# Hybrid attention and pooling step in split single precision: the adaLN gate as running sums on VectorE, and the second head pair's keys and queries as the third and fourth tile

## The chip, the cores and the metric

The kernel runs on 1 core of one Trainium2 chip. The metric is device microseconds (us) for one launch, from the first to the last instruction with what lies around them; lower is better. Before the change it takes 1430.79 us (median of 3 runs, 1429.45 to 1431.9).

## What is computed

One layer of a streaming encoder, for a prompt of 2048 tokens and a sample of 64 tokens with 128 cached ones, everything in float32:

```
m = silu(c) @ w_ada + b_ada                    # 1024 x 3072
shift, scale, gate = split(m, 3)
h = rmsnorm(x, g) * (1 + scale) + shift
p = h @ w_in                                   # q, k, v, attention gate, forget gate, pool input u, pool gate
attn = forgetting attention over 8 heads of 64 (scores plus a difference of summed log forget gates)
pool = trailing mean over 2/4/8/16 tokens minus the token, times w_pool, times pool_scale
z = concat(attn * silu(ag), pool * silu(pg))
y = rmsnorm(x + gate * (z @ w_out), final_g)
```

The third of the modulation that the change is about is `gate`: 2 rows (prompt and sample) of 1024, a product of the two conditioning vectors with columns 2048 to 3071 of `w_ada`. It is used only in the last stage. The keys, the values, the log forget gates and the pool tails are outputs too.

## The kernel before

The program is written by hand, engine by engine, with semaphores. Three stages follow each other: `stage_project`, `stage_attend`, `stage_out`. A float32 product is made of three matmuls over rounded parts: high weights by high data, low weights by high data, high weights by low data.

**The start of `stage_project`.** SP loads columns 0 to 2047 of `w_ada` in 8 slabs, and TensorE (PE) makes shift and scale from them (L563). Then comes the value loop over 17 tiles of 128 tokens: ACT squares and normalizes a tile, PE transposes it (L529), DVE modulates it (L823), ACT rounds it (`hhi`, L682), POOL takes the low part (`hlo`, L510), and PE makes the values and the forget gate from it (`value`, L552, 48 matmuls). `hhi` and `hlo` of all tokens stay in SBUF. The gate's third stands inside this loop: SP has loaded columns 2048 to 3071 of `w_ada` (`graw`, L409, 4 MB) behind the others, and before the fourth token tile (`GATE_AT = 3`) PE makes `gate()` (L537): 16 matmuls with 2 output rows and 512 columns. DVE adds the bias (L917), SP stores the two rows (L418).

**The tiles of `stage_project`.** `TILE_ORDER` lists 20 tiles of 128 output columns each: K and Q of head pair 0, then U and PG of the four pool groups, then Q and K of pairs 1 to 3, then the four AG tiles. Each tile has 5 chunks of tokens (512, 512, 512, 288, 288). In this text tiles count from 0, and chunk 2.1 is the second chunk of tile 2. `project_events()` writes one list of events, and each engine walks through it in that order and does its part of each event:

- `weights` n+1 stands at the start of tile n. SP loads the slice (`load_weights`, L377, one buffer `wraw`), ACT rounds it (L706), POOL takes the low part (L514). PE needs both parts at the first chunk of tile n+1.
- `chunk`: PE makes 24 matmuls (L597 to L599) into one of 5 accumulators. ACT and DVE empty it. For K and Q, ACT writes `ohi` (L780) and DVE `olo` (L959), two buffers each, and SP stores both in the next chunk's event (L386, L387). ACT writes `ohi` of a chunk only when the store of the one two before it has landed. For K, ACT first copies the chunk to `of` (L761, semaphore `kf_ok`).
- `k_rows`, in the event after each K chunk: PE transposes that copy (L630), DVE moves it to SBUF (L992), SP stores it (L465).

An engine is never ahead of itself in that list. Two places matter below. ACT rounds the weights of the next tile before it empties the first chunk of the present one. PE has the `k_rows` of a K chunk between the next two chunks:

```
                elif kind == "k_rows":
                    pe.wait_ge(kf_ok, K_CHUNKS.index(x.i) + 1)
```

At the end of tile 0, SP also issues 22 small DMAs of the summed log forget gates (L447 to L459), ahead of the weights of tile 2. Tile 1 is Q of pair 0 before and after. Tile 2 is U of group 0 before.

## Time and profile before

| | |
|---|---|
| runs | 1430.79 us median of 3 (1429.45 to 1431.9) |
| the profiled execution's own time | 1433.23 us |
| its span | 1431.5 us |
| PE busy in the span | 1298.6 us (91%) |
| DVE, ACT, POOL busy | 716.8 us (50%), 569.9 us (40%), 179.6 us (13%) |
| mean granted TensorE clock | 0.945 |
| value loop on PE | from about 49 us to 175 us |
| the 20 tiles on PE | from about 175 us to 666 us |

The profile is of one execution. A timeline row gives the start from the span's start, the duration, the engine, the line, the operation with output and inputs, and in brackets how long the engine was idle before it and what released it. A window row gives the busy time of each engine in a stretch. PEclk is the granted clock as a share of 2.4 GHz. A busy PE is not a PE at its peak, since matmuls are pipelined and their ends are modelled: the distance between starts tells more.

### The profile page before, as it was taken

How to read it: one execution, taken by the hardware profiler on the slowest of the kernel's cores; microseconds unless marked ns; L12 is line 12 of the kernel's file. 1: busy time of each engine (PE TensorE's matmuls, PEld its weight loads, DVE VectorE, ACT ScalarE, POOL GpSimd, SP SyncE). 2: the span in 40 equal slices, each digit the busy share in tenths (PEclk: the TensorE clock that was granted, in tenths of full speed). 3: DMA queues.
4: the chain of work that ended last, by engine and by line, in shares of the span. 5: the costliest groups of instructions: out<-in, count | busy, mean ns of one | idle time of the engine just before them, and what ended most of it. 6: DMA issues, size and time to landing. Idle time of an engine off the chain costs nothing. (4 is left out here: it accounts for less than half of the span.)

```text
span 1431.5 us, 19348 instructions
## 1 busy us (share of the span) xinstructions
PE 1298.6 (91%) x7007; PEld 1049.6 (73%) x7007; DVE 716.8 (50%) x1973; ACT 569.9 (40%) x1158; POOL 179.6 (13%) x196
## 2 busy tenths in 40 slices
PE   7899999999999999995699989999999991599996
PEld 1779988888888888885576676767767671488884
DVE  1646433244461111000588877888788881334434
ACT  3546411212112121111477676776777670211111
POOL 1213301101001010100000230131032023000000
PEclk9899999999999999998599999999999995799998
DMA  9636344112213434223913655739456413756662
GB/s 365 232 118 195 141 140 127 60 46 76 87 46 126 155 123 142 88 68 97 199 21 57 105 96 122 136 70 173 82 100 105 94 31 104 251 162 192 206 191 88
DMA packets 159644, 179.51 MB, mean 125 GB/s; under 512 B 34073, under 2 KB 123533, under 8 KB 154878
## 3 DMA queue, kind: packets, MB, share of 16 engines
q1 hardware_dynamic: 153294, 155.21, 42.0%
q10 hardware_dynamic: 5824, 21.50, 4.5%
q8 instruction: 56, 0.92, 0.3%
q0 software_dynamic: 432, 1.57, 0.3%
q14 instruction: 38, 0.31, 0.1%
HBM read 111.55 MB, written 66.69 MB: 125 GB/s over the span
## 5 line engine op out<-in xcount | busy, mean ns | idle before, releaser
L597 PE MATMUL prj_acc<-prj_hhi,til_whi 128*128 128x512 f32 (+1 forms) x800 | 286.5, 358 | 0.0
L599 PE MATMUL prj_acc<-prj_hlo,til_whi 128*128 128x512 f32 (+1 forms) x800 | 284.1, 355 | 0.0
L598 PE MATMUL prj_acc<-prj_hhi,til_wlo 128*128 128x512 f32 (+1 forms) x800 | 284.1, 355 | 0.0
L1386 ACT ACTIVATE att_whi<-att_tps 128x512 fp32r<-128x512 f32 x336 | 169.2, 516 | 118.8 <-PE att_tps L1352 116.0
L1416 DVE TENSOR_TENSOR att_wlo<-att_tps,att_whi 128x512 fp32r<-128x512 f32 x336 | 189.9, 584 | 32.1 <-ACT att_whi L1386 31.8
L1406 DVE TENSOR_SCALAR_CACHE_REDUCE att_wx<-att_sps 128x512 f32<-128x512 f32 x192 | 113.4, 619 | 131.0 <-PE att_sps L1337 127.0
L1336 PE MATMUL att_sps<-att_ka,att_qa 128*128 128x512 f32 (+4 forms) x328 | 153.3, 467 | 25.6 <-DMA att_kb<-scratch_fkd 23.7
L599 PEld LDWEIGHTS prj_acc<-prj_hlo,til_whi 128*128 128x128 f32 x800 | 150.8, 189 | 21.4
L597 PEld LDWEIGHTS prj_acc<-prj_hhi,til_whi 128*128 128x128 f32 x800 | 150.8, 189 | 20.9
L598 PEld LDWEIGHTS prj_acc<-prj_hhi,til_wlo 128*128 128x128 f32 x800 | 150.9, 189 | 20.7
L1524 PE MATMUL fin_acc<-fin_whi,fin_zh 128*128 128x512 f32 (+1 forms) x272 | 106.8, 393 | 45.1 <-DMA fin_zl<-scratch_z 45.1
L1364 PE MATMUL att_ops<-att_whi,att_vt 128*128 128x512 f32 x336 | 140.2, 418 | 0.0
L1352 PE MATMUL att_tps<-keep_ident,att_wx 128*128 128x128 f32 x672 | 118.1, 297 | 12.1 <-ACT att_wx L1380 7.4
L1337 PE MATMUL att_sps<-att_kb,att_qb 68*128 68x512 f32 (+4 forms) x328 | 126.9, 387 | 0.0
L1364 PE MATMUL att_ops<-att_wlo,att_vt 128*128 128x512 f32 x336 | 124.3, 371 | 0.0
L1352 PEld LDWEIGHTS att_tps<-keep_ident,att_wx 128*128 128x128 f32 x672 | 84.5, 151 | 43.9 <-issue 23.4
L1380 ACT ACTIVATE att_wx<-att_wx,att_nm 128x1024 f32<-128x1024 f32 (+1 forms) x96 | 99.0, 1033 | 29.5 <-DVE att_nm L1411 29.5
L1525 PE MATMUL fin_acc<-fin_wlo,fin_zh 128*128 128x512 f32 (+1 forms) x272 | 106.6, 392 | 0.0
L1526 PE MATMUL fin_acc<-fin_whi,fin_zl 128*128 128x512 f32 (+1 forms) x272 | 106.4, 391 | 0.0
L959 DVE SCALAR_TENSOR_TENSOR til_olo<-prj_acc,til_ohi 128x512 fp32r<-128x512 f32 (+1 forms) x40 | 23.8, 597 | 155.0 <-ACT til_ohi L780 155.0
L1336 PEld LDWEIGHTS att_sps<-att_ka,att_qa 128*128 128x128 f32 (+1 forms) x328 | 67.5, 206 | 45.3 <-DMA att_kb<-scratch_fkd 23.9
L514 POOL TENSOR_TENSOR til_wlo<-til_wraw,til_whi 128x1024 fp32r<-128x1024 f32 x20 | 48.1, 2406 | 408.7 <-ACT til_whi L706 408.7
(182 smaller groups left out, 1915.5 us busy)
## 6 DMA issues: line engine op xcount, KB each, us to landing
til_wraw<-in_w_in SPq DMA_DIRECT2D x20, 512.0 KB, 4.2
att_ka<-scratch_k SPq DMA_DIRECT2D x16, 560.0 KB
scratch_v<-val_vs SPq DMA_DIRECT2D x17, 512.0 KB, 4.4
att_qa<-scratch_q SPq DMA_DIRECT2D x16, 528.0 KB
val_xt<-in_x_prompt ACTq DMA_DIRECT2D x16, 512.0 KB, 4.4
ini_al<-in_w_ada SPq DMA_DIRECT2D x8, 1024.0 KB, 15.7
fin_zh<-scratch_z SPq DMA_DIRECT2D x16, 512.0 KB, 4.4
fin_zl<-scratch_z SPq DMA_DIRECT2D x16, 512.0 KB, 5.8
```

The lines of the kernel that those rows point to most:

```text
L597: pe.matmul(out, w[0][:, k, :], hhi[:, k, cs], start=(k == 0), stop=False)
L598: pe.matmul(out, w[1][:, k, :], hhi[:, k, cs], start=False, stop=False)
L599: mm = pe.matmul(out, w[0][:, k, :], hlo[:, k, cs], start=False, stop=(k == KT - 1))
L1336: pe.matmul(bank[0:x.m, 0:x.n], qa[e][:, q], ka[e][:, k], start=True, stop=False)
L1337: mm = pe.matmul(bank[0:x.m, 0:x.n], qb[e][:, q], kb[e][:, k], start=False, stop=not x.last)
L1352: mm = pe.transpose(bank[:, t * P:(t + 1) * P], weights(st, 4 * st.c + t)[:, x.w0:x.w0 + P], keep["ident"][:, :])
L1364: mm = pe.matmul(bank[:, x.skip:x.width], vt[e][0:x.keys, x.tile, :], part[b][0:x.keys, x.skip:x.width], start=(x.first and part is whi), ...
L1386: act.activation(whi[x.i % W_RING][0:x.keys, x.skip:x.width], tps[x.i % T_RING][0:x.keys, x.skip:x.width], ACT.Copy).then_inc(hi_ok, 1)
L1406: dve.tensor_scalar(weights(st, x.row)[0:x.m, x.w0:x.w0 + x.n], sps[x.i % S_RING][0:x.m, 0:x.n], 1.0, None, ALU.mult, ALU.max, accum_out=t ...
L1416: dve.tensor_tensor(wlo[b][0:x.keys, x.skip:x.width], tps[x.i % T_RING][0:x.keys, x.skip:x.width], raw(whi[b][0:x.keys, x.skip:x.width]), ...
L1524: pe.matmul(out, zh[b][:, k, 0:n], whi[:, k, cols], start=(k == 0), stop=False)
L1525: pe.matmul(out, zh[b][:, k, 0:n], wlo[:, k, cols], start=False, stop=False)
```

## The change

The product on PE in the value loop goes, and with it the 4 MB load. In its place:

- 8 slabs of 128 rows of the gate's columns are loaded one at a time into two buffers `gw` (event `gate_in`). Slabs 0 and 1 are issued at the end of tile 0, slab k+2 after DVE is done with slab k.
- DVE keeps two running sums `gs` of 128x1024, one per conditioning vector (event `gate`, k from 0 to 7): slab k times its column of the silu, added to the sum. One slab per chunk: slabs 0 to 4 in the chunks of tile 1, slabs 5 to 7 in the first three of tile 2.
- In tile 3, PE sums over the partitions with 4 matmuls against a matrix `pick` of zeros and ones (event `gate_sum`), DVE adds the bias, SP stores the rows. POOL makes `pick` with 3 memsets at the start.
- `gw` and `gs` lie where `u`, `dhi` and `dlo` lie later. ACT waits for the gate's store before it writes `u` of group 0.
- `TILE_ORDER` starts with K, Q of pair 0 and K, Q of pair 1. The U and PG tiles follow, two places later than before. Pairs 2 and 3 keep their place behind them, and the AG tiles theirs.

```diff
-TILE_ORDER = ([("K", 0), ("Q", 0)] + [(kind, g) for g in range(GROUPS) for kind in ("U", "PG")]
-              + [(kind, g) for g in range(1, PAIRS) for kind in ("Q", "K")] + [("AG", g) for g in range(PAIRS)])
+TILE_ORDER = ([(kind, g) for g in range(2) for kind in ("K", "Q")] + [(kind, g) for g in range(GROUPS) for kind in ("U", "PG")]
+              + [(kind, g) for g in range(2, PAIRS) for kind in ("Q", "K")] + [("AG", g) for g in range(PAIRS)])
...
+    gates = {(0, 4): [("gate_in", 0), ("gate_in", 1)], (2, 3): [("gate_bias", 0)], (3, 0): [("gate_sum", 0), ("gate_sum", 1)]}
+    for k in range(KT):
+        gates[1 + k // NCH, k % NCH] = [("gate", k)] + ([("gate_in", k + 2)] if k + 2 < KT else [])
...
+            ev += gates.get((t.n, c), [])
...
 # SP
-            for k in range(0, KT, 2):
-                sp.dma_start(graw[:, k:k + 2, :], wada[:, k:k + 2, 2 * D:]).then_inc(g_in, 16)
...
+                elif kind == "gate_in":
+                    if x >= 2:
+                        sp.wait_ge(ga_ok, 2 * (x - 1))
+                    sp.dma_start(gw[:, x % 2, :], wada[:, x, 2 * D:]).then_inc(g_in[x % 2], 16)
+                elif kind == "gate_bias":
+                    sp.wait_ge(ga_ok, 2 * (KT - 1))
+                    sp.dma_start(gate_b, io["b_ada"][:, 2 * D:].partition_broadcast(2)).then_inc(gb_in, 16)
...
 # PE
-            def gate():
-                pe.wait_ge(g_in, 64)
-                pe.wait_ge(hf_ok, KT * (GATE_AT + 1))
-                for n in range(2):
-                    for k in range(KT):
-                        mm = pe.matmul(xps[GATE_SLOT][0:2, n * 512:(n + 1) * 512], pair[:, k, :], graw[:, k, n * 512:(n + 1) * 512],
-                                       start=(k == 0), stop=(k == KT - 1))
-                mm.then_inc(g_full, 1)
...
+                elif kind == "gate_sum":
+                    pe.wait_ge(pick_ok, 3)
+                    pe.wait_ge(ga_ok, 2 * KT)
+                    for w in range(2):
+                        mm = pe.matmul(bank[0:2, :], pick[:, 2 * w:2 * w + 2], gs[:, w, x * 512:(x + 1) * 512],
+                                       start=(w == 0), stop=(w == 1))
+                    mm.then_inc(m_done, 1)
...
 # ACT
-                        if x.c == 0 and t.g >= 1:
+                        if x.c == 0 and t.g == 0:
+                            act.wait_ge(g_out, 16)
+                        elif x.c == 0:
                             act.wait_ge(d_ok, NP * t.g)
...
 # DVE
+                elif kind == "gate":
+                    dve.wait_ge(g_in[x % 2], 16 * (x // 2 + 1))
+                    for w in range(2):
+                        if x == 0:
+                            ins = dve.tensor_scalar(gs[:, w, :], gw[:, 0, :], pair[:, 0, w:w + 1], None, ALU.mult)
+                        else:
+                            dve.wait_ge(ga_ok, 2 * x - 1 + w)
+                            ins = dve.scalar_tensor_tensor(out=gs[:, w, :], in0=gw[:, x % 2, :], scalar=pair[:, x, w:w + 1],
+                                                           in1=gs[:, w, :], op0=ALU.mult, op1=ALU.add)
+                        ins.then_inc(ga_ok, 1)
```

How the change moves the instructions is shown at two places. The first is the SP queue, from the weights of tile 2 to the weights of tile 3. `til_wraw` is a weight slice, `gat_gw` a slab of the gate's columns, `scratch_k` and `scratch_q` are stores of chunks. Before:

```order
L377 DMA til_wraw<-in_w_in 128x8x128
L386 DMA scratch_k<-til_ohi 128x288
L387 DMA scratch_k<-til_olo 128x288
L465 DMA out_k_prompt<-til_row 128x128
L465 DMA out_k_prompt<-til_row 96x128
L465 DMA out_k_sample<-til_row 64x128
L386 DMA scratch_q<-til_ohi 128x512
L387 DMA scratch_q<-til_olo 128x512
L386 DMA scratch_q<-til_ohi 128x512
L387 DMA scratch_q<-til_olo 128x512
L386 DMA scratch_q<-til_ohi 128x512
L387 DMA scratch_q<-til_olo 128x512
L386 DMA scratch_q<-til_ohi 128x288
L387 DMA scratch_q<-til_olo 128x288
L377 DMA til_wraw<-in_w_in 128x8x128
```

And now:

```order
L457 DMA gat_gw<-in_w_ada 128x1024 x2
L378 DMA til_wraw<-in_w_in 128x8x128
L387 DMA scratch_k<-til_ohi 128x288
L388 DMA scratch_k<-til_olo 128x288
L469 DMA out_k_prompt<-til_row 128x128
L469 DMA out_k_prompt<-til_row 96x128
L469 DMA out_k_sample<-til_row 64x128
L457 DMA gat_gw<-in_w_ada 128x1024
L387 DMA scratch_q<-til_ohi 128x512
L388 DMA scratch_q<-til_olo 128x512
L457 DMA gat_gw<-in_w_ada 128x1024
L387 DMA scratch_q<-til_ohi 128x512
L388 DMA scratch_q<-til_olo 128x512
L457 DMA gat_gw<-in_w_ada 128x1024
L387 DMA scratch_q<-til_ohi 128x512
L388 DMA scratch_q<-til_olo 128x512
L457 DMA gat_gw<-in_w_ada 128x1024
L387 DMA scratch_q<-til_ohi 128x288
L388 DMA scratch_q<-til_olo 128x288
L457 DMA gat_gw<-in_w_ada 128x1024
L378 DMA til_wraw<-in_w_in 128x8x128
L387 DMA scratch_q<-til_ohi 128x288
```

Two slabs stand ahead of the weights of tile 2, and one slab ahead of each store of tile 1 and of the weights of tile 3. Each of these five slabs waits until DVE has added the slab two before it.

The second is ACT, from the weights of tile 2 on (`til_whi`), through tile 1 (`til_ohi`), to the weights of tile 3 and the chunks of tile 2. Before:

```order
L706 ACTIVATE til_whi<-til_wraw 128x1024
L780 ACTIVATE til_ohi<-prj_acc 128x512 x3
L780 ACTIVATE til_ohi<-prj_acc 128x288 x2
L706 ACTIVATE til_whi<-til_wraw 128x1024
L774 ACTIVATE til_u<-prj_acc 128x512 x3
L774 ACTIVATE til_u<-prj_acc 128x288
L774 ACTIVATE til_u<-prj_acc 128x224
L774 ACTIVATE til_u<-prj_acc 128x64
```

And now:

```order
L704 ACTIVATE til_whi<-til_wraw 128x1024
L780 ACTIVATE til_ohi<-prj_acc 128x512 x3
L780 ACTIVATE til_ohi<-prj_acc 128x288 x2
L704 ACTIVATE til_whi<-til_wraw 128x1024
L759 ACTIVATE til_of<-prj_acc 128x512
L780 ACTIVATE til_ohi<-prj_acc 128x512
L759 ACTIVATE til_of<-prj_acc 128x512
L780 ACTIVATE til_ohi<-prj_acc 128x512
L759 ACTIVATE til_of<-prj_acc 128x512
L780 ACTIVATE til_ohi<-prj_acc 128x512
```

Tile 2 is a K tile now: behind the weights of tile 3 stand the copies `til_of`, on which PE's transposes wait.

## Rows read from the trace of the kernel before

**Rows 1.** windows of two stretches: us, busy (x instructions) by engine, PEclk, DMA share, GB/s.

```profile
72.00:108.00 36.00, 36.00 (x229) 25.86 (x227) 15.44 (x56) 15.15 (x26) 7.14 (x3) 1.00 0.40 119
251.00:287.00 36.00, 36.00 (x184) 30.75 (x184) 10.64 (x21) 9.40 (x15) 4.82 (x2) 1.00 0.18 59
```

**Rows 2.** waits of PE from 0 to 660 us: who for whom, total, times, longest.

```profile
PE vps_vps L552 <- POOL prj_hlo L510: 1.8, 1, 1.8
PE prj_mps L606 <- DMA til_of<-in_cache_k: 1.8, 1, 1.8
```

**Rows 3.** timeline of PE around the gate's product: start us, us, what.

```profile
70.61 13.89 PE L537 MATMUL vps_xps<-ini_ah,prj_silu 128*2 128x512 f32 x32
84.44 1.09 PE L529 MATMUL vps_xps<-keep_ident,val_xn 128*128 128x128 f32 x8
```

**Rows 4.** timeline of POOL in the value loop, a row per token tile.

```profile
67.83 2.40 POOL L510 TENSOR_TENSOR prj_hlo<-val_hf,prj_hhi 128x1024 fp32r<-128x1024 f32 x1 [4.25 <-ACT prj_hhi L682]
74.45 2.35 POOL L510 TENSOR_TENSOR prj_hlo<-val_hf,prj_hhi 128x1024 fp32r<-128x1024 f32 x1 [4.23 <-ACT prj_hhi L682]
```

**Rows 5.** timeline of ACT: tile 1 and the start of tile 2.

```profile
222.12 1.06 ACT L706 ACTIVATE til_whi<-til_wraw 128x1024 fp32r<-128x1024 f32 x1 [15.05 <-DMA til_wraw<-in_w_in]
223.09 1.07 ACT L780 ACTIVATE til_ohi<-prj_acc 128x512 fp32r<-128x512 f32 x2
229.45 0.60 ACT L780 ACTIVATE til_ohi<-prj_acc 128x512 fp32r<-128x512 f32 x1 [5.29 <-DMA scratch_q<-til_olo]
232.37 0.41 ACT L780 ACTIVATE til_ohi<-prj_acc 128x288 fp32r<-128x288 f32 x1 [2.32 <-DMA scratch_q<-til_olo]
...
238.73 1.06 ACT L706 ACTIVATE til_whi<-til_wraw 128x1024 fp32r<-128x1024 f32 x1 [4.72 <-DMA til_wraw<-in_w_in]
239.70 0.58 ACT L774 ACTIVATE til_u<-prj_acc 128x512 f32<-128x512 f32 x1
```

**Rows 6.** timeline of DVE: tile 1.

```profile
223.70 0.69 DVE L959 SCALAR_TENSOR_TENSOR til_olo<-prj_acc,til_ohi 128x512 fp32r<-128x512 f32 x1 [14.85 <-ACT til_ohi L780]
...
224.90 0.67 DVE L959 SCALAR_TENSOR_TENSOR til_olo<-prj_acc,til_ohi 128x512 fp32r<-128x512 f32 x1
...
234.05 0.46 DVE L959 SCALAR_TENSOR_TENSOR til_olo<-prj_acc,til_ohi 128x288 fp32r<-128x288 f32 x1 [0.78 <-ACT til_ohi L780]
```

**Rows 7.** timeline of the SP queue: tile 1.

```profile
226.38 0.58 SPq L386 DMA_DIRECT2D scratch_q<-til_ohi  x1
227.01 0.44 SPq L387 DMA_DIRECT2D scratch_q<-til_olo  x1
...
227.98 0.45 SPq L387 DMA_DIRECT2D scratch_q<-til_olo  x1
```

**Rows 8.** windows, columns as in rows 1: the data of two stores.

```profile
228.00:230.00 2.00, 2.00 (x17) 2.00 (x16) 0.00 (x0) 0.55 (x1) 0.00 (x0) 1.00 1.04 384
```

**Rows 9.** by line: DVE instructions like the added ones, ns min/median/max.

```profile
L1574 DVE SCALAR_TENSOR_TENSOR fin_o<-fin_y,fin_st,fin_fg x17: 1277/1285/1286, 1259.2 to 1426.8; 128x1024 f32<-128x1024 f32 x16, 64x1024 f32<-64x1024 f32 x1
...
L874 DVE CAST til_dhi<-til_sb x10: 185/426/429, 243.8 to 374.7; 128x512 fp32r<-128x512 f32 x8, 128x64 fp32r<-128x64 f32 x2
```

**Rows 10.** line L377, the weight slices: issue to landing.

```profile
DMA to landing us min/median/max: 3.9/4.2/5.3
```

**Rows 11.** timeline of PE: first matmuls of chunks 2.1 and 2.2.

```profile
235.42 0.39 PE L597 MATMUL prj_acc<-prj_hhi,til_whi 128*128 128x512 f32 x1
...
241.01 0.40 PE L597 MATMUL prj_acc<-prj_hhi,til_whi 128*128 128x512 f32 x1
```

**Rows 12.** chain that ended last, in time: PE after its 45 us wait.

```profile
1231.58 0.79 PE fin_acc L1524
...
1235.66 0.24 PE fin_acc L1524
```

**Rows 13.** DVE and POOL at once: both engines' timelines.

```profile
240.52 2.31 DVE L861 TENSOR_TENSOR til_sa<-til_u 128x526 f32<-128x526 f32 x1
...
239.87 2.40 POOL L514 TENSOR_TENSOR til_wlo<-til_wraw,til_whi 128x1024 fp32r<-128x1024 f32 x1 [14.20 <-ACT til_whi L706]
```

More of the change, by code:

```diff
@@ L144, in chunk_in @@
     return lambda kind, x: kind == "chunk" and x.tile.kind in kinds
[L147 removed]
+M_USES = uses(lambda kind, x: kind in ("cache", "state", "f_sum", "f_turn", "k_rows", "mix", "tails", "gate_sum"), M_RING)
 F_EV = {}
@@ L200, in stage_project @@
         tri = s.sb("tri", [P, P])
+        pick = s.sb("pick", [P, 4])
         with Scope(nc, "val") as a:
@@ L230, in stage_project @@
             gsc = b.sb("gsc", [P, T])
+            with Scope(nc, "gat") as g:
+                gw = g.sb("gw", [P, 2, D])
+                gs = g.sb("gs", [P, 2, D])
+            u = b.sb("u", [P, U_ALL])
+            dhi = [b.sb(f"dhi{n}", [P, 512], F32R) for n in range(D_RING)]
+            dlo = [b.sb(f"dlo{n}", [P, 512], F32R) for n in range(D_RING)]
             sa = b.sb("sa", [P, HIST + 512])
             sb_ = b.sb("sb", [P, HIST + 512])
-            dhi = [b.sb(f"dhi{n}", [P, 512], F32R) for n in range(D_RING)]
-            dlo = [b.sb(f"dlo{n}", [P, 512], F32R) for n in range(D_RING)]
         with Scope(nc, "vps") as a:
@@ L252, in stage_project @@
         x_in = [s.sem(f"x_in{n}") for n in range(2)]
+        g_in = [s.sem(f"g_in{n}") for n in range(2)]
         v_out = [s.sem(f"v_out{n}") for n in range(2)]
@@ L284, in token_rows @@
             return io[f"{name}_prompt"][0, 0, t * P:(t + 1) * P] if t < NQ else io[f"{name}_sample"][0, 0]
-        def turn_slot(t):
-            return t % 2 if t < GATE_AT + 2 else (t + 1) % 2
         def v_slot(t):
@@ L459, in _ @@
                         sp.dma_start(dram["fkd"][r, :, DEC:DEC + PAST], src).then_inc(f_out, 16)
+                elif kind == "gate_in":
[5 more added lines that the diff above has]
+                    sp.dma_start(gate_b, io["b_ada"][:, 2 * D:].partition_broadcast(2)).then_inc(gb_in, 16)
+                elif kind == "gate_sum" and x == 1:
+                    m_wait(sp, m_free, ("gate_sum", 1), 1)
+                    sp.dma_start(dram["gate"][:, :], grow).then_inc(g_out, 16)
                 elif kind == "k_rows":
@@ L503, in _ @@
             pool.memset(fx[:, :, :], 0.0).then_inc(fill, 1)
+            pool.memset(pick[:, :], 0.0).then_inc(pick_ok, 1)
+            pool.wait_ge(pick_ok, 1)
+            pool.memset(pick[:, 0:1], 1.0).then_inc(pick_ok, 1)
+            pool.memset(pick[:, 3:4], 1.0).then_inc(pick_ok, 1)
             for g, w in enumerate(WINDOWS):
@@ L519, in turn @@
             def turn(t):
-                n, b = rows_of(t), turn_slot(t)
+                n, b = rows_of(t), t % 2
                 pe.wait_ge(xn_ok, t + 1)
-                if t == GATE_AT + 2:
-                    pe.wait_ge(hf_ok, KT * t)
-                elif t == GATE_AT + 3:
-                    pe.wait_ge(g_ok, 2)
-                elif t >= 2:
+                if t >= 2:
                     pe.wait_ge(hf_ok, KT * (t - 1))
@@ L820, in modulate @@
                     dve.wait_ge(lo_ok, t - 1)
-                src = xps[turn_slot(t)]
+                src = xps[t % 2]
                 for k in range(KT):
@@ L911, in _ @@
             for t in range(NT):
-                if t == GATE_AT:
-                    dve.wait_ge(g_full, 1)
-                    dve.wait_ge(gb_in, 16)
-                    for n in range(2):
-                        cs = slice(n * 512, (n + 1) * 512)
-                        dve.tensor_tensor(grow[:, cs], xps[GATE_SLOT][0:2, cs], gate_b[:, cs], ALU.add).then_inc(g_ok, 1)
                 if t + 4 < NT:
@@ L982, in _ @@
                         last.then_inc(m_free if n else f_part, 1)
+                elif kind == "gate":
[8 more added lines that the diff above has]
+                        ins.then_inc(ga_ok, 1)
+                elif kind == "gate_sum":
+                    m_wait(dve, m_done, ("gate_sum", x), 1)
+                    dve.wait_ge(gb_in, 16)
+                    cs = slice(x * 512, (x + 1) * 512)
+                    dve.tensor_tensor(grow[:, cs], mps[M_USES["gate_sum", x].slot][0:2, :], gate_b[:, cs], ALU.add).then_inc(m_free, 1)
                 elif kind == "k_rows":
```

25 lines of the change are left out of this document (5 added, 20 removed).

## The prediction

> **What bounds the kernel now.** I read four views, in this order. The windows say who is full: in the value loop and among the tiles PE is busy 36.00 us of 36.00 at full clock, while DVE has 15 and 11 us of work, ACT 15 and 9 [rows 1]. So what PE is spared there comes off the time, unless PE then waits. The waits of PE say where it waits before 660 us: behind the start, 1.8 us for the first `hlo` and 1.8 us for a load at the tiles' first chunk [rows 2]; among the tiles never. The timelines of ACT, DVE and the SP queue in tile 1 say how near the others are to letting PE wait. There the reader is to see a stretch that runs late. The weights of tile 2 land only at 222.12, behind the 22 small DMAs, and ACT has idled 15.05 us for them [rows 5]. PE has run ahead into its five accumulators, so that all of tile 1 is emptied in a hurry after that. The change adds work for DVE and the DMA queue in just this stretch.
>
> Clock times below are those of the trace of before. In the changed kernel all of them come 13.8 us earlier, which changes no distance.
>
> **1. The product in the value loop goes.** PE's 32 passes start at 70.61 and the next work at 84.44 [rows 3]: -13.8 us. All of it is on the path, if the others keep up without this pause. They do. The low part for the fourth token tile starts at 67.83 and takes 2.40 us, so it is there at 70.2; PE would want it after the transposes, at 71.7. The next one ends at 76.8 and is wanted 6.6 us after the first, at 78.3 [rows 4]. The 4 MB that are not loaded there and DVE's two additions were hidden; they give nothing. If POOL were late instead, PE would wait the difference, which these rows put below zero.
>
> **2. The sum over partitions in tile 3.** 4 matmuls of 2x512, two passes each like the 32 for 16 above: 8 x 13.83/32 = +3.5 us, all on PE. DVE's two additions, the bias load and the store lie beside some 20 us of PE work before group 0's `u`. If DVE were late with slab 7, PE would wait here too. By the chain below that slab is added some 6 us before.
>
> **3. The running sums on DVE.** Slabs 1 to 7 need two instructions like L1574, 1.285 us: 2.6 us a slab. Slab 0 has one input and stays in SBUF, as the cast L874: 0.185 us for 64 columns and 0.426 for 512 make 0.54 ns a column and 0.70 us for 1024, so 1.4 us [rows 9]. By itself this fits in a chunk of 5.6 us (from 235.42 to 241.01 for 24 matmuls [rows 11]). What matters is the chain that it lengthens.
>
> **4. The weights of tile 3.** SP issues them behind slab 6, which waits until DVE has added slab 4. That stands behind `olo` of the last chunk of tile 1. Step by step:
>
> - The weights of tile 2 have two slabs of 512 KB ahead of them. At 384 GB/s [rows 8] that is 2.8 us: they land at 222.1 + 2.8 = 224.9.
> - DVE starts the second `olo` 2.8 us after ACT's start on the weights (222.12 to 224.90) [rows 5, 6]. Now slab 0 takes that place: 227.7 to 229.1.
> - SP then issues slab 2 and the store of chunk 1.0. How long that store takes behind a slab no row shows. The first store of the pair at 226.38 had little ahead of it: `olo` issued at 227.01 had landed at 229.45, or 2.4 us. The second had 512 KB ahead: issued at 227.98, landed at 232.37, 4.4 us [rows 5, 7]. With the 1.05 us to issue the slab and the first half, the ends are 3.5 and 5.4 us. I take 5.4, since the second store also had 512 KB ahead.
> - 229.1 + 5.4 = 234.5: ACT writes `ohi` of chunk 1.2, DVE `olo`, 1.3 us together. Slab 2: 235.8 to 238.4.
> - The store of chunk 1.2 lands at 243.8. `ohi` and `olo` of the short chunk 1.4 take 0.85 us, slab 4 takes 2.6: 247.2.
> - SP issues slab 6 and 0.4 us later the weights of tile 3. They take 4.2 us in the median, 5.3 at most [rows 10], and 1.4 for the slab ahead: 253.2. Before, they were there at 238.73.
> - ACT rounds them and copies chunk 2.0: 0.97 + 0.58 us [rows 5]. `kf_ok` comes at 254.8.
>
> PE comes to the transposes of chunk 2.0 when chunk 2.1 is done, at 241.01 [rows 11]. It waits 13.8 us. Queued behind this wait are chunk 2.2 and all that follows; nothing else of PE's can go ahead. Before, tile 2 was a U tile without transposes, and ACT at 238.73 was in time. Lower end: the slabs delay the first weights by no more than the 0.9 us of their issue, stores take 3.5 us, the last weights 4.2 us with nothing for the slab: 223.0, 227.2, 234.6, 241.5, landing at 246.1, a wait of 6.7 us. Upper end: the weights at their slowest, 1.0 us more, and DVE held up by POOL. DVE took 2.31 us for an addition with 526 columns, of which 1.75 lay under a POOL instruction [rows 13], and slab 0 would start while POOL works on the weights of tile 2, to 228.5: 0.8 us more. That makes 15.6 us.
>
> The Trainium skill (page GPSIMD Engine Reference, section Key points) says that GpSimd shares its SBUF interfaces with VectorE and contends with its instructions in a 2-port mode or with two SBUF inputs. The trace agrees, with the 2.31 us above. All 16 added instructions are of these kinds, but only slab 0 meets POOL on the chain, so the rule makes 0.8 us here.
>
> **5. The clock after the wait.** After a long wait PE starts at half clock: from 1231.58 to 1235.66 it starts 9 matmuls, and full speed would take 9 x 0.233 = 2.1 us [rows 11, 12]. +2.0 us. How long the half clock lasts after a shorter wait these rows don't show; the ends 1.5 and 2.5 are an estimate, a quarter to each side.
>
> **6. The new order otherwise.** U, PG and the first `z` stores come two tiles later, with the same neighbours. Tile 1's later `ohi` and `olo` stay inside the five accumulators: chunk 2.2 needs chunk 1.2 emptied at 235.8, and would start at 241. Nothing. The weights of tile 2 are ready at 224.9 + 1.1 + 2.4 = 228.4, and PE wants them at 229.8. That cover is 1.4 us. If it goes, PE waits there and the later wait shrinks by the same. POOL's 3 memsets lie in 40 us of idle time: nothing. The end of the stage and the two stages behind it are untouched.
>
> **The sum.** -13.8 + 3.5 + 13.8 + 2.0 = +5.5 us against the profiled execution's 1433.2, which is 2.4 above the median; against the median 1430.8 it gives **1436.3 us**. The ends: -13.8 + 3.5 + 6.7 + 1.5 = -2.1 (1428.7), and -13.8 + 3.5 + 15.6 + 2.5 = +7.8 (1438.6). A measurement of this kernel can tell about 0.2%, 2.9 us, from no change: 1427.9 to 1433.7.
>
> **The rivals.**
>
> *A. The wait is there but short, and the change comes out even.* The stores and weights land as if nothing were ahead of them, the low end above, or half way. For it: 2.4 us is what an undisturbed store took, and the DMA share is only 0.40 in the windows. Against it: the store behind another took 4.4 us, and the new stretch has a slab ahead of each. Half way (wait 10.3, clock 2.0) gives +2.0: 1432.8. So A covers 1428.7 to 1433.7.
> The Trainium skill (page DMA: Bandwidth & Descriptors, section Anatomy of one DMA, for the GpSimd path) gives 2.0 us plus bytes over 436 GB/s. For a slab and a store, 1 MB, that is an estimate of 4.4 us from the first issue where I take 5.4, and for slab and weights 4.4 where I take 6.0. By it the wait would be 3.6 us shorter: 1432.7. The trace speaks against it: 512 KB of weights took 4.2 us, where the page gives 3.2.
>
> *B. No wait, faster.* ACT must be done with chunk 2.0's copy by 241.0, so the weights must land by 239.4 and slab 4 be added by about 235. That needs tile 1 not to run late at all: its last chunk ends at 229.8 (5.6 before 235.42), and `ohi`, `olo` and slab 4 take 3.5. It decides for this if the weights of tile 2 come 7 us earlier than in the trace. For it: in all later K tiles the weights are early enough, and PE never waits. Against it: the 22 DMAs are still there. Time: -10.3, 1420.5.
>
> *C. PE does not gain in the value loop.* If the pause let POOL and ACT catch up, removing it moves a wait behind it; all 13.8 us would come back: +19, 1450. Against it are rows 4 and 1.
>
> *D. The change is not what it says.* The instructions' order shows that the 32 passes are gone and the slabs are there. No chance of its own.
>
> **How the numbers follow.** The chain gives the wait in every row I can find, and only its size is open: 0.60 for the forecast, slower by over 2.9 us, own range 1433.7 to 1439. A has 0.27, all within 0.2%. B has 0.11, faster. C has 0.02. So faster 0.11, same 0.27, slower 0.62. The range from 1428.7 to 1439.0 leaves out B, C and little else.
>
> **What would show it.** In the profile after: no L537-like passes in the value loop and its next stretch 13.8 us earlier; 8 passes of `gat_gs` of 3.5 us in all; among PE's waits one new one, before the transposes of `til_of`, 7 to 16 us long, from about 227 (241.0 less 13.8); ACT's rounding of the weights of tile 3 released by their DMA, near 239 (253 less 13.8); PEclk near half for 4 us after it. I am wrong if that wait is missing, if it is under 10 us (then the landings were too long in my chain), or if PE waits in the value loop.

## The result, and the profile after

The changed kernel takes 1436.53 us (median of 16 runs, 1431.99 to 1444.6), the kernel before 1430.63 in the same rounds (16 runs, 1426.86 to 1434.59): a ratio of 1.0045, 95% interval 1.0030 to 1.0061. It is slower by 6.4 us. The profiled execution took 1443.56 us with a span of 1441.8, 7 us above the median, so its own end is no measure; its stretch up to the end of the tiles is.

PE's waits from 150 to 720 us, beside those of [rows 2]: engine, line, who for whom, total, times, longest.

```profile
PE prj_mps L623 <- ACT til_of L759: 12.5, 1, 12.5
```

One new wait, at the place that the prediction names. PE's timeline shows it, and below it the sum over partitions (start us, us, what, idle before):

```profile
169.83 0.66 PE L599 MATMUL prj_mps<-keep_ident,til_of 128*128 128x128 f32 x4 [1.63 <-DMA til_of<-in_cache_k]
...
240.53 1.08 PE L623 MATMUL prj_mps<-keep_ident,til_of 128*128 128x128 f32 x4 [12.52 <-ACT til_of L759]
...
262.79 3.59 PE L629 MATMUL prj_mps<-gat_gs,prj_pick 128*2 128x512 f32 x8
266.31 0.50 PE L590 MATMUL prj_acc<-prj_hhi,til_whi 128*128 128x512 f32 x1
```

The first row stands at 183.11 us in the trace of before, so the value loop gave 13.28 us between these two executions. In the other versions below in which the product is gone tile 0 starts between 161.6 and 163.0 us, so this number is good to some 0.7 us. The wait ended when ACT had copied chunk 2.0, and ACT had waited for the weights of tile 3. ACT's timeline, which answers to [rows 5]:

```profile
210.52 1.06 ACT L704 ACTIVATE til_whi<-til_wraw 128x1024 fp32r<-128x1024 f32 x1 [16.70 <-DMA til_wraw<-in_w_in]
211.49 1.07 ACT L780 ACTIVATE til_ohi<-prj_acc 128x512 fp32r<-128x512 f32 x2
220.80 0.60 ACT L780 ACTIVATE til_ohi<-prj_acc 128x512 fp32r<-128x512 f32 x1 [8.24 <-DMA scratch_q<-til_olo]
...
230.03 0.41 ACT L780 ACTIVATE til_ohi<-prj_acc 128x288 fp32r<-128x288 f32 x1 [5.35 <-DMA scratch_q<-til_olo]
238.85 1.06 ACT L704 ACTIVATE til_whi<-til_wraw 128x1024 fp32r<-128x1024 f32 x1 [8.41 <-DMA til_wraw<-in_w_in]
239.81 0.58 ACT L759 ACTIVATE til_of<-prj_acc 128x512 f32<-128x512 f32 x1
```

DVE's timeline has the links between, slab 0 and slab 4 (compare [rows 6]):

```profile
213.30 1.97 DVE L981 TENSOR_SCALAR gat_gs<-gat_gw,prj_silu 128x1024 f32<-128x1024 f32 x2
...
230.47 0.46 DVE L953 SCALAR_TENSOR_TENSOR til_olo<-prj_acc,til_ohi 128x288 fp32r<-128x288 f32 x1 [2.91 <-ACT til_ohi L780]
230.84 2.47 DVE L984 SCALAR_TENSOR_TENSOR gat_gs<-gat_gw,prj_silu,gat_gs 128x1024 f32<-128x1024 f32 x2
```

And the SP queue what follows the end of each sum (compare [rows 7]):

```profile
215.30 0.35 SPq L457 DMA_DIRECT2D gat_gw<-in_w_ada  x1
215.70 0.43 SPq L387 DMA_DIRECT2D scratch_q<-til_ohi  x1
...
233.34 0.33 SPq L457 DMA_DIRECT2D gat_gw<-in_w_ada  x1
233.72 0.43 SPq L378 DMA_DIRECT2D til_wraw<-in_w_in  x1
```

Slab 0 is added at 215.3; at 215.30 SP issues slab 2 and only then the store of chunk 1.0, whose `olo` DVE had finished before it began the sum. The store lands at 220.80 and lets ACT go on with chunk 1.2. The same happens to chunk 1.2's store, and at 233.3 to the weights of tile 3.

The clock behind the wait, by windows (columns as in [rows 1]; the number before the DMA share is the granted clock):

```profile
229.00:231.00 2.00, 0.00 (x0) 0.00 (x0) 0.53 (x2) 0.41 (x1) 0.00 (x0) 1.00 1.01 331
231.00:233.00 2.00, 0.00 (x0) 0.00 (x0) 2.00 (x2) 0.00 (x0) 0.00 (x0) 0.89 0.38 136
233.00:240.00 7.00, 0.00 (x0) 0.00 (x0) 0.31 (x1) 1.15 (x2) 0.02 (x1) 0.50 0.65 192
...
244.00:246.00 2.00, 2.00 (x6) 1.61 (x5) 2.00 (x4) 0.00 (x0) 0.00 (x0) 0.50 0.45 33
246.00:248.00 2.00, 2.00 (x9) 1.57 (x9) 2.00 (x2) 0.00 (x0) 0.00 (x0) 0.95 0.63 220
```

It falls from 2.4 to 1.2 GHz while PE is idle, and PE works at 1.2 GHz from 240.5 to about 246.

The starts of each tile's first matmul on PE give a ledger. A tile is counted from its own first matmul to that of the next one; the last column is PE's last matmul of the tiles.

| us | tile 0 starts | tile 2 (K1) takes | tile 3 (Q1) takes | tiles end |
|---|---|---|---|---|
| before | 175.6 | (a U tile) | (a PG tile) | 664.8 |
| new order alone | 175.9 | 24.7 | 23.5 | 665.0 |
| change | 162.3 | 40.0 | 27.3 | 671.9 |

Against the new order alone the change starts 13.6 us sooner, loses 15.4 in tile 2 and 3.8 in tile 3, and ends the tiles 6.9 us later. The 1.3 us between these numbers are spread over the other tiles. They are no part of the wait: from the start of tile 4 to the end of the tiles PE takes 387.9 us here and 386.8 with the new order alone, and 387.9 too in the version below with one slab alone. Why, these runs don't show. The medians differ by 4.9 us (1431.6 and 1436.5), those of the change and the kernel before by 6.4 in the same rounds, so the two stages behind gave nothing back that can be told from the scatter.

### The profile page after: what moved, and what is told of

Same layout as the page of the kernel before. It is cut to its first block and busy times, and to the rows that moved or that the text cites. A ratio compares the mean times of both kernels' runs of the same rounds, so it can differ in the third digit from the quotient of the medians.

```text
span 1441.8 us, 19332 instructions
## 1 busy us (share of the span) xinstructions
PE 1293.1 (90%) x6983; PEld 1048.9 (73%) x6983; DVE 733.7 (51%) x1989; ACT 569.2 (39%) x1158; POOL 179.6 (12%) x199
## 5 line engine op out<-in xcount | busy, mean ns | idle before, releaser
L1425 DVE TENSOR_TENSOR att_wlo<-att_tps,att_whi 128x512 fp32r<-128x512 f32 x336 | 189.8, 584 | 32.1 <-ACT att_whi L1395 30.6
L1345 PEld LDWEIGHTS att_sps<-att_ka,att_qa 128*128 128x128 f32 (+1 forms) x328 | 67.5, 206 | 45.5 <-DMA att_kb<-scratch_fkd 24.3
```

The source lines that it names most:

```text
L1345: pe.matmul(bank[0:x.m, 0:x.n], qa[e][:, q], ka[e][:, k], start=True, stop=False)
L1425: dve.tensor_tensor(wlo[b][0:x.keys, x.skip:x.width], tps[x.i % T_RING][0:x.keys, x.skip:x.width], raw(whi[b][0:x.keys, x.skip:x.width]), ...
```

## The experiments

Tiles count from 0 and chunk 2.1 is tile 2's chunk 1, as before. Each ratio is against the kernel before on the same chip, with its 95% interval; diffs are against the changed kernel if nothing else is said.

My theory: SP, whose queue is in order, holds each store, and at last the weights of tile 3, behind a wait for DVE's sum, and each link of that chain lets the next start later. The rivals: the new tile order alone costs the time; the 4 MB of slabs crowd the DMA engines; DVE's 20 us of sums are too much for this stretch.

**The order alone** (the kernel before, with one edit).

```diff
-TILE_ORDER = ([("K", 0), ("Q", 0)] + [(kind, g) for g in range(GROUPS) for kind in ("U", "PG")]
-              + [(kind, g) for g in range(1, PAIRS) for kind in ("Q", "K")] + [("AG", g) for g in range(PAIRS)])
+TILE_ORDER = ([(kind, g) for g in range(2) for kind in ("K", "Q")] + [(kind, g) for g in range(GROUPS) for kind in ("U", "PG")]
+              + [(kind, g) for g in range(2, PAIRS) for kind in ("Q", "K")] + [("AG", g) for g in range(PAIRS)])
```

> The kernel before with the new tile order alone: the gate's product stays in the value loop, K of pair 1 is tile 2. Theory 1 (the chain of slabs, stores and sums makes the weights of tile 3 late): without slabs they land as before, near 238.7, the copy of chunk 2.0 is done near 240.3, and PE, ready at 241.0, does not wait. Time as before, 1430.6 within 3 us. Rival (the order in itself is the loss, since a K tile so early meets late weights): PE waits most of the 12.5 us before the transposes of chunk 2.0, and the time is some 1440 to 1445. Rival 3 (the slabs' bytes alone): as theory 1.

1431.63 us, ratio 1.0005 (0.9986 to 1.0024), and no wait of PE among the tiles. The order is not the cause.

**The sums six chunks later**, away from the stretch behind the small DMAs.

```diff
+    gates = {(2, 0): [("gate_in", 0), ("gate_in", 1)]}
     for k in range(KT):
-        gates[1 + k // NCH, k % NCH] = [("gate", k)] + ([("gate_in", k + 2)] if k + 2 < KT else [])
+        gates[divmod(2 * NCH + 1 + k, NCH)] = [("gate", k)] + ([("gate_in", k + 2)] if k + 2 < KT else [])
+    gates[3, 3] = gates[3, 3] + [("gate_bias", 0)]
+    gates[3, 4] = [("gate_sum", 0), ("gate_sum", 1)]
```

> The change with the eight sums eleven chunks in instead of five: slabs 0 and 1 are issued in chunk 2.0 behind the weights of tile 3, the sums are in chunks 2.1 to 3.3, the sum over partitions after chunk 3.4. Theory 1: tile 1, which runs late, has no slabs any more, so the weights of tile 3 land some 13 us earlier and PE's wait of 12.5 us and the half clock behind it (2.8 us) are gone, to within 1 us. Time 1436.5 - 15.3 = 1421 (1419 to 1424), faster than both kernels. Rival (eight slabs of DVE work and 4 MB crowd out the K tiles wherever they stand): the wait moves to tile 2 or 3, 5 us or more, and the time is over 1427.

1430.82 us, ratio 1.0016 (0.9997 to 1.0036): a miss. The wait at the transposes is gone (tile 2 takes 24.7 us), and another stands in tile 3. Waits of PE:

```profile
PE prj_mps L631 <- DVE gat_gs L986: 6.7, 1, 6.7
```

It is the same chain moved: the weights of tile 4 were issued at 248.88 behind slab 6 and landed at 254.14, so ACT and DVE were late with tile 3, and with them slab 7: its sum ended at 272.04, and PE had been ready at 265.5. So it is not only the stretch behind the small DMAs that can't bear it.

**The weights of tile 3 ahead of slab 6.**

```diff
+    gates[1, 4] = [("gate", 4)]
+    gates[2, 0] = [("gate_in", 6)] + gates[2, 0]
```

> The change with slab 6 issued behind the weights of tile 3 instead of ahead of them. Theory 1: the weights now wait only for the sum of slab 3 (227.6 in the trace after), not of slab 4 (233.3). They are issued near 229 instead of 233.7, the wait falls by 4.5 to 5 us to about 7.7, and the time to 1431 to 1432.5. Rival (the bytes of the slabs ahead in the queue make them late): only the 1.4 us of one slab are gained, 1435.

1433.92 us, ratio 1.0023 (1.0005 to 1.0042); the wait is 9.3 us, between the two expectations. The weights were issued at 229.42, 4.3 us sooner and near the 229 expected, but they took 5.8 us to land where the changed kernel's took 5.1. Taking slab 6 and its wait from in front of the weights shortens the wait by 3.2 us. The rest is made further ahead in the chain.

**Weights of tile 2 and slabs 0 and 1 ahead of the 22 small DMAs.**

```diff
 elif kind == "f_turn":
+    load_weights(sp, 2)
+    for n in range(2):
+        sp.dma_start(gw[:, n, :], wada[:, n, 2 * D:]).then_inc(g_in[n], 16)
```

> The change with the weights of tile 2 and slabs 0 and 1 issued ahead of the small DMAs of the log forget gates. Theory 1 (the chain starts late because tile 1 does): ACT has the weights of tile 2 at the start of tile 1, chunk 1.0 is emptied at once, the sum of slab 0 is done near 206 instead of 215.3, slab 4 near 222 to 225 instead of 233.3. PE's wait falls from 12.5 to 0 to 4 us, time 1422 to 1427. Rival (lateness at the start of tile 1 does not matter, the pace of store, split and sum does): the wait stays over 8 us, time over 1432.

1434.96 us, ratio 1.0035 (1.0018 to 1.0052), the wait 10.5 us: a miss. The weights of tile 2 landed at 195.16, 15 us sooner, and slab 0 was added by 200.1, but those of tile 3 landed only 4.2 us sooner, at 234.70. Of these 4.2 us the wait shows 2.0, since in this execution PE came to it 2 us sooner too. In the trace of the change PE ran at 1.2 GHz from about 171 to 174.5 us, in tile 0; in this one the granted clock is 1.00 there. ACT's `ohi` of chunk 1.1 now waited until 209.15 for the store of chunk 0.4, which SP could issue only at 206.74, behind the small DMAs. With two `ohi` and `olo` buffers, a late store holds the split as well as late weights do.

**The slabs on POOL's queue.** SP loses all waits for sums.

```diff
-elif kind == "gate_in":
-    if x >= 2:
-        sp.wait_ge(ga_ok, 2 * (x - 1))
-    sp.dma_start(gw[:, x % 2, :], wada[:, x, 2 * D:]).then_inc(g_in[x % 2], 16)
...
+slabs = {2: (0, 1, 2, 3), 3: (4, 5, 6, 7)}
 for t in TILES:
+    for x in slabs.get(t.n, ()):
+        if x == 0:
...
+        if x >= 2:
+            pool.wait_ge(ga_ok, 2 * (x - 1))
+        pool.dma_start(gw[:, x % 2, :], wada[:, x, 2 * D:]).then_inc(g_in[x % 2], 16)
     pool.wait_ge(wt_hi, t.n + 1)
```

> The eight slabs are issued by POOL (from its own queue, between the low halves of the weights) in place of SP, so SP never waits for a running sum and the stores and weights are behind no slab on its queue. If the wait at tile 2's transposes is SP's, because its stores and the weights of tile 3 stand behind waits for the sums, it falls from 12.5 us to 0 to 4 us and the kernel runs in 1420 to 1425 us. If it comes from the 4 MB of slabs on the DMA engines, whichever queue carries them, the wait stays at 8 us or more and the time at 1430 to 1436 us. The small DMAs still hold the stores until 205 us, as they did with the new order alone, which had no wait.

1429.13 us, ratio 0.9971 (0.9952 to 0.9990): the first version faster than before, though short of the 1420 to 1425 expected. The wait at the transposes doesn't show, and the weights of tile 3 arrive 8.2 us sooner than in the changed kernel. ACT's timeline:

```profile
221.17 0.41 ACT L786 ACTIVATE til_ohi<-prj_acc 128x288 fp32r<-128x288 f32 x1 [0.69 <-DMA scratch_q<-til_olo]
224.00 0.41 ACT L786 ACTIVATE til_ohi<-prj_acc 128x288 fp32r<-128x288 f32 x1 [2.42 <-DMA scratch_q<-til_olo]
230.61 1.06 ACT L710 ACTIVATE til_whi<-til_wraw 128x1024 fp32r<-128x1024 f32 x1 [6.20 <-DMA til_wraw<-in_w_in]
```

With chunk 2.0 copied at 232.2, PE on its old schedule (228.0) would still have waited some 4 us for it. It came later, since it had a new wait, for POOL, at the start of tile 2. First PE's waits, then POOL's timeline:

```profile
PE prj_acc L596 <- POOL til_wlo L528: 4.5, 1, 4.5
```

```profile
213.61 0.53 POOL L526 DMA_DIRECT2D gat_gw<-in_w_ada  x1 [37.74 <-DVE gat_gs L987]
216.60 0.53 POOL L526 DMA_DIRECT2D gat_gw<-in_w_ada  x1 [2.46 <-DVE gat_gs L990]
217.15 2.35 POOL L528 TENSOR_TENSOR til_wlo<-til_wraw,til_whi 128x1024 fp32r<-128x1024 f32 x1
```

The low half of tile 2's weights could have started at about 210.3 (ACT begins the high half at 209.14, and in the changed kernel POOL follows 1.1 us later). It stood behind POOL's own waits for the sums of slabs 0 and 1: the mistake of the change, made again on another engine.

**The sums narrowed** (the slabs whole).

```diff
-    ins = dve.scalar_tensor_tensor(out=gs[:, w, :], in0=gw[:, x % 2, :], scalar=pair[:, x, w:w + 1],
-                                   in1=gs[:, w, :], op0=ALU.mult, op1=ALU.add)
+    ins = dve.scalar_tensor_tensor(out=gs[:, w, 0:16], in0=gw[:, x % 2, 0:16], scalar=pair[:, x, w:w + 1],
+                                   in1=gs[:, w, 0:16], op0=ALU.mult, op1=ALU.add)
```

> Slabs 1 to 7 are loaded whole, and every wait and semaphore of the sums stays, but VectorE adds 16 of their 1024 columns (the gate is left uncomputed in the other columns but for slab 0's part). If VectorE's 2.5 us a slab is part of the chain of stores and slabs, as my prediction had it (three slabs between the weights of tile 2 and those of tile 3), the wait shrinks by 6 to 8 us, to 4 to 7 us, and the time to about 1426 to 1429 us. If the chain is made of DMA times alone (slab after slab and store after slab), the wait stays at 10 us or more.

1433.9 us, ratio 1.0011 (0.9993 to 1.0029), the wait 9.7 us, 2.8 shorter. Neither theory's number, and the first one's was wrongly worked out: it counts three sums, but slab 0's stays whole in this edit, so only those of slabs 2 and 4 shrink, from 2.47 to 0.37 us each, 4.2 us in all. The chain did shorten by about that at first, though the weights of tile 2 came 0.7 us later than in the changed kernel: `ohi` of chunk 1.4 at 228.29 and the weights issued at 229.88, where the changed kernel has 230.03 and 233.72. Then they took 6.1 us to land instead of 5.1. Part of what DVE spared was spent in the transfers.

**The slabs narrowed** (the sums whole).

```diff
+    n = D if x < 2 else 16
-    sp.dma_start(gw[:, x % 2, :], wada[:, x, 2 * D:])
+    sp.dma_start(gw[:, x % 2, 0:n], wada[:, x, 2 * D:2 * D + n])
```

> Slabs 2 to 7 load 16 of 1024 columns (8 KB in place of 512 KB); all waits, semaphores and VectorE's full-width sums stay (the gate's other columns are built from slabs 0 and 1 over and over). If the stores' 5 us and the slabs' 4.2 us, both on queues full of slab bytes, are what stretches the chain, stores land in 2 to 3 us and the wait shrinks by 6 us or more, to under 6.5 us, at 1424 to 1429 us. If the order of waits on SP and VectorE's sums alone make it, the wait stays at 9 us or more.

1433.23 us, ratio 1.0009 (0.9989 to 1.0029), the wait 8.7 us, 3.8 shorter, just outside both expectations. The store behind slab 2 landed 2.9 us after its issue (216.21 to 219.09) where it took 5.1 before, so bytes matter. But with 3 MB gone, more than two thirds of the wait is still there.

**One slab alone**, the ceiling.

```diff
-    for k in range(KT):
-        gates[1 + k // NCH, k % NCH] = [("gate", k)] + ([("gate_in", k + 2)] if k + 2 < KT else [])
+    gates[0, 4] = [("gate_in", 0)]
+    gates[1, 0] = [("gate", 0)]
...
-                    pe.wait_ge(ga_ok, 2 * KT)
+                    pe.wait_ge(ga_ok, 2)
```

> Only slab 0 is loaded and summed (the other seven parts of the gate are left out); the sum over partitions, the bias and the store stay. It is the ceiling of the change: the product gone from the value loop (13.3 us in the profile of the change) and no chain behind it. Every theory expects no wait at the transposes; with the 13.3 us kept to the end and 3.5 to 4 us given for the sum over partitions the time is 1420 to 1422 us. If the stages behind give part of the 13.3 us back even without the sums, it is 1424 us or more.

1422.02 us (4 runs), ratio 0.9924 (0.9896 to 0.9952), no wait among the tiles, which end at 655.9. Against the new order alone that is 9.2 us sooner: about what the value loop gave less the sum over partitions. The idea of the change is sound, and its chain costs all of the gain and more.

**POOL's queue, with the low halves of the weights ahead** (the diff is against the first version with POOL's queue).

```diff
-slabs = {2: (0, 1, 2, 3), 3: (4, 5, 6, 7)}
+slabs = {2: (0, 1), 3: (2, 3, 4, 5, 6), 4: (7,)}
```

> The slabs stay on POOL's queue, but POOL takes the low half of tile 2's weights before it waits for slab 0's sum, and that of tile 3 before the last slab. With all slabs ahead of them tile 2 began 4.5 us late, and PE ran at half clock behind that. If POOL's order made those 4.5 us, PE waits nowhere among the tiles, tile 2 takes 24 to 25 us, and the kernel runs in 1421 to 1424 us, as with one slab alone (1422.0 us): all of the chain's cost is then the order on the queues. If the bytes of the slabs or VectorE's sums still hold something (the transposes of the third tile again), a wait of 3 us or more shows there and the time is 1426 us or more.

1426.34 us, ratio 0.9982 (0.9962 to 1.0002). The wait for POOL is gone, and a wait of 3.3 us shows at the transposes, the rest that the run with the slabs first had hidden behind its wait for POOL: the weights of tile 3 are there at 230.15, as in that one (230.61). So the 1421 to 1424 us expected did not come; the other expectation did, a wait of 3 us or more and 1426 us. By the ratios, and by PE's time from the start of tile 0 to the end of the tiles (499.4 and 499.6 us), this version is no faster than the one before it. POOL's queue takes 9.2 us off the wait of 12.5, and is not enough for all of it.

**Still on SP, each slab behind the store.**

```diff
-        gates[1 + k // NCH, k % NCH] = [("gate", k)] + ([("gate_in", k + 2)] if k + 2 < KT else [])
+        gates[1 + k // NCH, k % NCH] = ([("gate_in", k + 1)] if 1 <= k < KT - 1 else []) + [("gate", k)]
```

> The slabs stay on SP. Only their place moves: slab k + 2 is issued one chunk later, so SP issues the store of a chunk first and waits for the sum that VectorE makes behind that chunk's low half only then. If the wait comes from SP holding each store behind the sum of the same chunk, stores are issued 2.5 us or more earlier each, in pairs where they are late, and the wait at the transposes falls from 12.5 us to 6 us or less: 1424 to 1430 us. If it is enough for the wait that slabs, stores and weights share SP's queue, each slab now comes later to its sum and the wait stays at 9 us or more, 1433 to 1437 us.

1432.19 us, ratio 1.0015 (0.9996 to 1.0035), the wait 7.3 us. It lies between the two expectations. Of the 5.2 us that it takes off, the stores can't have all: slab 6 now stands behind the weights of tile 3 too, the edit of the third experiment, which was worth 3.2 by itself. If the two add up, that leaves 2.0 us for letting each store go before the wait for the sum. The weights of tile 3 were issued at 227.67, 6.1 us sooner than in the changed kernel, and took 6.7 us to land in place of 5.1. With the slabs off SP's queue 4 more went, down to 3.3.

**Four slabs in DVE's idle stretch**, on POOL's queue (the diff is against the first version with it).

```diff
+    gates = {(0, 4): [("gate", k) for k in range(4)], (2, 0): [("gate_bias", 0)], (2, 2): [("gate_sum", 0), ("gate_sum", 1)]}
+    for k in range(4, KT):
+        gates[1, k - 3] = [("gate", k)]
...
-slabs = {2: (0, 1, 2, 3), 3: (4, 5, 6, 7)}
+slabs = {2: (0, 1, 2, 3, 4, 5), 3: (6, 7)}
```

> As with POOL's queue, and slabs 0 to 3 are summed in the stretch in which VectorE is idle while SP issues the small DMAs (195 to 210 us in the profile of the change), slabs 4 to 7 at chunks 1 to 4 of tile 1, with the sum over partitions in tile 2. If the sums fit there, they are done by 230 us, no wait for them or for the weights of tile 3 shows, and the time is that of the run beside it, 1421 to 1424 us. If slabs 2 to 5 on POOL in front of the low half of tile 2's weights are late again (slab 3's sum is to be done by 207 us), tile 2 starts late by 2 to 5 us: 1425 to 1430 us.

1427.25 us, ratio 0.9988 (0.9967 to 1.0008), a wait of 2.2 us at the transposes. The low half of tile 2's weights was not late and the first sums fitted, so the second expectation has the time right for the wrong reason. ACT had the weights of tile 2 at 210.03, 48.2 us after the start of tile 0; with the new order alone it had them after 45.8. From there to the landing of tile 3's weights it took 18.1 us, with the new order alone 14.9. So slabs on another queue, none of them ahead of anything on SP's, still go with later landings there.

**The small DMAs spread**, on the version with the low halves ahead. Of the 22, 20 go five at a time.

```diff
+    for r, at in enumerate(((1, 1), (1, 3), (2, 1), (2, 3))):
+        gates[at] = gates.get(at, []) + [("f_rows", r)]
...
     m_wait(sp, m_free, ("f_turn", 0), 1)
+elif kind == "f_rows":
     hi, (lo, nhi, nlo) = raw(fhi[:, :, :]), (fr[:, i, :, :] for i in range(3))
-    for r, (q, k) in enumerate(((hi, None), (None, nhi), (lo, None), (None, nlo))):
+    for r, (q, k) in list(enumerate(((hi, None), (None, nhi), (lo, None), (None, nlo))))[x:x + 1]:
```

> The slabs on POOL's queue with the weights' low halves ahead, as in the run that still waited 3.3 us at the transposes; and of the 22 small DMAs that SP issues in one go (192 to 204 us), 20 are issued five at a time at four later chunks of tiles 1 and 2. If that block of SP is what makes the weights of tile 2 land at 209 us and leaves the stores behind it late, the weights of tile 2 land at about 197 to 200 us, no wait shows among the tiles, and the time is that of one slab alone, 1420 to 1424 us. If the last wait comes from the slabs' bytes beside the stores, it stays at 2 us or more and the time at 1425 to 1428 us.

1422.55 us (6 runs), ratio 0.9944 (0.9925 to 0.9963): faster than both kernels, and at the ceiling: from the start of tile 0 to the end of the tiles PE takes 494.2 us, with one slab alone 494.3. PE waits nowhere among the tiles, and tile 2 takes 24.7 us. The weights of tile 2 landed at 203.93, somewhat later than the 197 to 200 expected, and those of tile 3 at 225.03. Windows of the stretch from 190 to 245 us, first the changed kernel, then this one:

```profile
190.00:245.00 55.00, 42.48 (x210) 35.83 (x210) 22.04 (x33) 7.46 (x15) 4.77 (x2) 0.89 0.53 159
```

```profile
190.00:245.00 55.00, 55.00 (x302) 47.70 (x301) 30.60 (x45) 10.91 (x23) 8.05 (x8) 1.00 0.72 222
```

The same 4 MB, the same sums, 222 GB/s in place of 159 and DVE at 30.6 us in place of 22.0. This settles it between the theories: over this stretch neither the DMA engines nor DVE were full in the changed kernel. They waited in a chain. The bytes have a part in the chain's links, though: for 2 us at a time the DMA engines were full (1.01 from 229 to 231), and without the bytes of six slabs the wait was 3.8 us shorter.

All versions side by side, read from ACT's and SP's timelines. Dates are us after the first matmul of tile 0, which takes out how early an execution came there.

| version | weights of tile 2 landed | weights of tile 3 issued | landed | wait at the transposes |
|---|---|---|---|---|
| new order alone | 45.8 | 56.5 | 60.6 | none |
| change | 48.2 | 71.4 | 76.5 | 12.5 |
| sums six chunks later | 45.8 | 56.3 | 60.3 | none (6.7 in tile 3) |
| weights of tile 3 ahead of slab 6 | 49.1 | 67.5 | 73.3 | 9.3 |
| weights of tile 2 ahead of the small DMAs | 33.1 | 67.3 | 72.6 | 10.5 |
| POOL's queue | 47.0 | 62.7 | 68.5 | none (4.5 at tile 2's start) |
| sums narrowed | 48.9 | 67.6 | 73.7 | 9.7 |
| slabs narrowed | 48.2 | 68.1 | 72.7 | 8.7 |
| one slab alone | 47.2 | 57.7 | 62.0 | none |
| POOL's queue, low halves ahead | 47.1 | 61.8 | 67.4 | 3.3 |
| each slab behind the store | 48.5 | 64.6 | 71.3 | 7.3 |
| four slabs early | 48.2 | 60.4 | 66.3 | 2.2 |
| small DMAs spread | 41.0 | 56.4 | 62.1 | none |

Where PE waits at the transposes it comes there at 65.7 on this scale (63.8 with the weights of tile 2 ahead of the small DMAs), and ACT needs about 1.5 us from the landing to the copy of chunk 2.0. So the landing date alone gives the wait, within 0.2 us in each row: the weights have to be there by about 64.2. Between issue and landing lie 4.0 to 4.3 us in the three versions with no slab issued in tile 1 (new order alone, sums later, one slab alone), and 4.6 to 6.7 in the others.

## Why the prediction was right

**Part 1, the product: -13.8, measured -13.28**, which the scatter of tile 0's start can't tell from 13.8. POOL and ACT kept up as argued. Rival C is out: PE does not wait in the value loop.

**Part 2, the sum over partitions: +3.5, measured 3.52** (262.79 to 266.31).

**Part 3, the sums: 2.6 us a slab, measured 2.47**; slab 0 1.97 where I had 1.4, because its first instruction lay under POOL's, 1.30 us and then 0.75. That is the contention that I put into the upper end, 0.8 us, and it came to about 0.6: where slab 0 did not meet POOL, with the weights of tile 2 ahead of the small DMAs, it took 1.40 us. The same shows with POOL's queue: slab 6, begun 0.3 us after POOL's low half, took 4.43 us instead of 2.47. The Trainium skill (page GPSIMD Engine Reference, section Key points) states this contention on the shared SBUF interfaces; the trace agrees. In the changed kernel slab 5 met POOL too and took 3.11 us, but not on the chain.

**Part 4, the wait: 13.8, measured 12.5.** Link by link, with 13.8 taken off my times: weights of tile 2 at 211.1 (measured 210.5), slab 0 added 215.3 (215.3), store landed 220.7 (220.8), slab 2 added 224.6 (224.5), store landed 230.0 (230.0), slab 4 added 233.4 (233.3), weights of tile 3 landed 239.4 (238.9), chunk 2.0 copied 241.0 (240.4). PE came to the wait at 228.0, not 227.2, half a microsecond of it because part 1 gave less. The dates agree better than the links: slab 0 was added on the forecast date because the weights came 0.6 us sooner than I had them and its sum took 0.6 longer, which is luck. The store's 5.4 us behind a slab, the disputed choice, was right: from the sum's end at 215.3 to 220.8 are 5.5. So rival A fell with its landing times. The rule of the Trainium skill (page DMA: Bandwidth & Descriptors, section Anatomy of one DMA, stated for the GpSimd path) that would have given it is 2.0 us plus bytes over 436 GB/s. For the 512 KB of a weight slice that makes an estimate of 3.2 us. On SP's queue their median here was 4.5 us, and the measurement decides.

The chain's dates hold, but the share of each link does not read off it. By the dates, slabs 2 and 4 account for 5 us of sums. With 4.2 us of these taken out the wait fell by 2.8: of the difference 0.7 is a later start in that execution, and about 0.9 went into the landing of the weights. Three other edits that let the weights of tile 3 go sooner, by 4.3 to 6.1 us, had landings of 5.3 to 6.7 us, where the changed kernel's took 5.1; that the transfers then met more company is likely, but no run shows it by itself.

**Part 5, the clock: +2.0, measured about 2.9.** This term was too small, and past my upper end of 2.5: tile 2 takes 15.4 us more than with the new order alone, of which 12.5 are the wait. PE ran at 1.2 GHz for 5.7 us; in [rows 12] I had read 4.1. With waits of 3.3, 7.3, 8.7, 9.3, 9.7 and 10.5 us in the other runs, tile 2 lost 1.8, 2.2, 1.6, 2.8, 2.6 and 2.3 us beyond the wait, counted the same way. The loss does not simply follow the length of the wait. A shorter wait with half clock behind it stood in the trace of before, and my rows stop short of it: the 1.8 us at the first chunks in [rows 2], behind which the granted clock is 0.52 from 184 to 186 us and 0.63 from 186 to 188.

**Part 6, the order: nothing, measured +0.05%**, inside what can be told from nothing. PE began tile 2 without a wait, so the cover of tile 2's weights held too. What this part has wrong is that the end of the stage is untouched: in the changed kernel the tiles from 4 on take 1.1 us more, though not by the order, since the version with the new order alone hasn't got this.

The sum was +5.5 and came to +6.4 by the ratio. That the forecast of 1436.3 us lies 0.2 from the measured 1436.53 is partly luck: the mechanism is the one forecast, but the wait was put 1.3 us too long, and the clock 0.9 too short, tile 3 0.3 too short and the 1.3 us of the other tiles at nothing. Rival B needed tile 1 not to run late. The version that has no wait spreads the small DMAs and has the slabs off SP's queue, with the low halves of the weights ahead of them. It gives 1422.55 us, where B's working had 1420.5. The queue alone was not enough (3.3 us of wait); whether spreading alone would be, with the slabs on SP's queue, was not tried. Moving tile 2's weights ahead of the small DMAs was not enough, contrary to what B says decides it: they came 15 us earlier and a wait of 10.5 us stayed.

Also not tried: more than two `ohi` and `olo` buffers, which would let a late store pass.

## What to carry to other kernels

A transfer that waits for an engine's result holds everything behind it on its queue, so ask of each added wait what stands behind it there and whose work that is; the added work itself had room here, and the same 4 MB and 20 us of sums cost nothing once they were off that queue and the small DMAs ahead of the chain were spread. Moving the wait to another engine moves the question with it: on POOL it held the low half of the weights. And when a wait is made of a chain, walk it date by date to size it, but take it apart one edit at a time and look at the date of the last link and not at the wait alone: here a link that was shortened gave back part of it in the next landing.

## What the runs showed of the hardware that I had not expected

- After the 12.5 us wait PE worked at 1.2 GHz for 5.7 us, which cost 2.9 us. PE had been idle since 228.0; the granted clock was 0.89 from 231 to 233 and 0.50 from there until 246. Shorter waits went both ways: behind a wait of 1.7 us in tile 0, with one slab alone, the clock was 0.58 and 0.57 from 170 to 174, and behind one of the same length, in the first version with POOL's queue, it stayed at 1.00, and tile 0 took 29.2 us in place of 30.8.
- Slabs on POOL's queue were slower to land than on SP's: 5.4 us in the median (3.8 to 6.9) in the first version with POOL's queue, where the changed kernel's took 4.2 (3.8 to 4.8). DVE waited 2.4 us for them in all, PE did not. The queue, and not the load on the DMA engines alone, may be part of it; these runs don't separate the two.
- With the slabs narrowed the eight loads, six of 8 KB and two of 512 KB, took 1.8 us from issue to landing in the median (1.6 to 4.8); the changed kernel's eight of 512 KB took 4.2.
